# Loads, modulation and first projection reordered at the start of an eight-core hybrid SSM and attention layer

### Which function is being tuned?

```python
mod  = SiLU(cond) @ w_mod + b_mod        # shift1, scale1, gate1, shift2, scale2, gate2
xm   = rmsnorm(x, g) * (1 + scale1) + shift1
u, q, k, v, gate_s, gate_a = split(xm @ w_in)
# SSM: per direction d and group, 64 complex states, scanned over time
lam_bar = exp(lam * dt)
b_bar   = ((lam_bar - 1) / lam) * B
h       = scan(lam_bar, b_bar @ u);  y += real(C @ h)
...
merged = sigmoid(gate_s) * S + sigmoid(gate_a) * A;  x += gate1 * (merged @ w_out)
xm2 = rmsnorm(x) * (1 + scale2) + shift2;  x += gate2 * conv_ffn(xm2)
```

### What does the change do?

- SyncE: the constants are loaded in another order; the load of `ssmb` (B of both directions) is gone from the start, since B now comes with C in one load per round (`ssmbc`). Each direction has a slab buffer of its own (PS0, PS1).
- A slab has 85 columns a group where it had 117: Ba and Bb are no longer in it. The factor (lam_bar - 1)/lam is multiplied into L7re and L7imS instead.
- GpSimd waits for the third token block before it issues the first weight.
- w_mod's 16 blocks come in pairs (shift rows, scale rows) through three buffers; the fourth takes w_u's first block. TensorE computes a pair, ScalarE adds the bias, VectorE makes the gain, and both apply it to two rows of xm. From the third pair on, TensorE waits for ScalarE's bias of two pairs before.
- u's first two tiles are accumulated in six PSUM banks row by row as rows of xm appear, ahead of the barrier. TensorE's order in the first SSM round is shifted by one to two u tiles.
- The norm's 1/sqrt is Ln and Exp on ScalarE where it was Sqrt on ScalarE and a reciprocal on VectorE.

```diff
-for _nm, _n in (("L7re", 8), ("L7imS", 8), ("LCreS", 8), ("LCim", 8), ("Ba", 16), ("Bb", 16), ("cb", 16), ("sb", 16), ("ca", 10),
+for _nm, _n in (("L7re", 8), ("L7imS", 8), ("LCreS", 8), ("LCim", 8), ("cb", 16), ("sb", 16), ("ca", 10),
                 ("sa", 10), ("rho", 1)):
...
-    worder = [("wmod", b) for b in range(16)] + [("wu", b) for b in range(4)]
+    worder = [("wmod", b) for p in range(8) for b in (p, 8 + p)]
+    worder.insert(8, ("wu", 0))
+    worder += [("wu", b) for b in range(1, 4)]
...
+    wslot, wprev, last = {}, {}, {}
+    for i, w in enumerate(worder):
+        wslot[w] = i % NS if i >= 17 else 3 if w[0] == "wu" else (i - (i > 8)) % 3
+        wprev[w] = last.get(wslot[w])
+        last[wslot[w]] = w
+    assert [wslot[w] for w in (("wupa", 20), ("wupb", 20), ("wupa", 21), ("wupb", 21))] == [0, 1, 2, 3]
 
     def weights(nm, b, k):
         n = int(np.prod(IN_SPECS[nm][2:]))
-        return wbuf[windex[nm, b] % NS][:, :n].rearrange("p (k n) -> p k n", k=k)
+        return wbuf[wslot[nm, b]][:, :n].rearrange("p (k n) -> p k n", k=k)
 
     def wsem(nm, b):
-        return "w%d" % (windex[nm, b] % NS)
+        return "w%d" % wslot[nm, b]
 
     def pool_weights(e, lo, hi):
         for i in range(lo, hi):
             nm, b = worder[i]
             n = int(np.prod(IN_SPECS[nm][2:]))
-            if i >= NS:
-                e.wait_ge(*at("pe_lin", ("w",) + worder[i - NS]))
-            e.dma_start(out=wbuf[i % NS][:, :n], in_=din[nm][b].rearrange("p k n -> p (k n)")).then_inc(
-                *done("w%d" % (i % NS), (nm, b), by=16))
+            if wprev[nm, b]:
+                e.wait_ge(*at("pe_lin", ("w",) + wprev[nm, b]))
+            e.dma_start(out=wbuf[wslot[nm, b]][:, :n], in_=din[nm][b].rearrange("p k n -> p (k n)")).then_inc(
+                *done(wsem(nm, b), (nm, b), by=16))
...
-    PS = tile("PS", NG * NSLAB)
...
+    PS = [tile("PS%d" % d, NG * NSLAB) for d in range(2)]
...
-    cslab = [tile("cslab%d" % i, 2 * GC * 16) for i in range(2)]
+    cslab = [tile("cslab%d" % i, 4 * GC * 16) for i in range(2)]
...
-    CONST0 = (("cond", cond_f), ("bmod", bmod), ("gvec", gvec), ("sgn", sgn), ("ssmp", ssmp_t), ("psw", psw_f), ("mmask", mmask))
+    CONST0 = (("ssmp", ssmp_t), ("cond", cond_f), ("sgn", sgn), ("bmod", bmod), ("gvec", gvec), ("psw", psw_f), ("mmask", mmask))
 
     def sp_start(e):
         for nm, t in CONST0:
@@ -408,48 +414,87 @@
         for bi in range(4):
             e.dma_start(out=x3[:, :, bi * 320:(bi + 1) * 320], in_=din["xT"][:, :, bi * 320:(bi + 1) * 320]).then_inc(
                 *done("ld_x0%d" % bi, "x", by=16))
-            if bi == 1:
-                e.dma_start(out=ssmb_t, in_=din["ssmb"][0].rearrange("p a n -> p (a n)")).then_inc(*done("ld_b", 0, by=16))
         for d in range(2):
             e.wait_ge(*at("pre_dve", (d, "end")))
-            e.dma_start(out=slab_T[d].rearrange("q p n -> p q n"), in_=PS3).then_inc(*done("st_slab", d, by=16))
-            if d == 0:
-                e.dma_start(out=ssmb_t, in_=din["ssmb"][1].rearrange("p a n -> p (a n)")).then_inc(*done("ld_b", 1, by=16))
-        e.wait_ge(*at("st_slab", 1))
+            e.dma_start(out=slab_T[d].rearrange("q p n -> p q n"), in_=PS3[d]).then_inc(*done("st_slab", "all", by=16))
+        e.wait_ge(*at("st_slab", "all"))
 
     def pool_consts(e):
         e.dma_start(out=ident_b, in_=din["ident"]).then_inc(*done("const_b", "all", by=16))
         e.dma_start(out=psw_b, in_=din["psw"]).then_inc(*done("const_b", "all", by=16))
-
-    psm = bank(0)
-
-    def pe_mod_a(e, b):
-        if b == 0:
+        e.wait_ge(*at("ld_x02", "x"))
+
+
+    def pair_bank(p):
+        return bank(7 if p % 2 else 0)
+
+    def pe_pair(e, p):
+        if p == 0:
             e.wait_ge(*at("scb", "all"))
-        e.wait_ge(*at(wsem("wmod", b), ("wmod", b)))
-        wv = weights("wmod", b, 16)
-        for mi in range(2):
-            ci = b * 2 + mi
-            for k in range(16):
-                mm = e.matmul(psm[:, ci * 2:ci * 2 + 2], lhsT=wv[:, k, mi * 128:(mi + 1) * 128], rhs=scv[:, k, :],
-                              start=(k == 0), stop=(k == 15))
-        mm.then_inc(*done("pe_lin", ("w", "wmod", b)))
+        if p >= 2:
+            e.wait_ge(*at("modv", p - 2))
+        for h, b in enumerate((p, 8 + p)):
+            e.wait_ge(*at(wsem("wmod", b), ("wmod", b)))
+            wv = weights("wmod", b, 16)
+            for mi in range(2):
+                c0 = h * 4 + mi * 2
+                for k in range(16):
+                    mm = e.matmul(pair_bank(p)[:, c0:c0 + 2], lhsT=wv[:, k, mi * 128:(mi + 1) * 128], rhs=scv[:, k, :],
+                                  start=(k == 0), stop=(k == 15))
+            mm.then_inc(*done("pe_lin", ("w", "wmod", b)))
+
+    nring = Banks(book, psum, [1, 2])
 
     def pe_norm1(e, bi):
         if bi == 0:
             e.wait_ge(*at("ones", "all"))
         sq3 = sq_t.rearrange("p (k t) -> p k t", k=16)
-        ps = ring.take(e, "n1_act", ("rt", bi))
+        ps = nring.take(e, "n1_act", ("rt", bi))
         e.wait_ge(*at("n1_act", ("sq", bi)))
         for k in range(16):
             mm = e.matmul(ps[:, :320], lhsT=ones_b, rhs=sq3[:, k, :], start=(k == 0), stop=(k == 15))
         mm.then_inc(*done("n1_pe", bi))
 
+
+    def u_bank(m, ti):
+        return 1 + 3 * m + ti
+
+    def pe_u_rows(e, p):
+        if p == 0:
+            nring.cleared(e, (1, 2))
+            e.wait_ge(*at(wsem("wu", 0), ("wu", 0)))
+        wv = weights("wu", 0, 16)
+        for k in (2 * p, 2 * p + 1):
+            e.wait_ge(*at("xm_dve" if k % 2 == 0 else "xm_act", k))
+            for m in range(2):
+                for ti, (t0, n) in enumerate(TB):
+                    mm = e.matmul(bank(u_bank(m, ti))[:, :n], lhsT=wv[:, k, m * 128:(m + 1) * 128], rhs=xm3[:, k, t0:t0 + n],
+                                  start=(k == 0), stop=(k == 15))
+                    if k == 15 and m == 1 and ti == 2:
+                        mm.then_inc(*done("pe_lin", ("wu", m, ti), ("w", "wu", 0)))
+                    elif k == 15:
+                        mm.then_inc(*done("pe_lin", ("wu", m, ti)))
+
     def pe_start(e):
-        for b in range(16):
-            pe_mod_a(e, b)
-            if b in (4, 6, 10, 12):
-                pe_norm1(e, (4, 6, 10, 12).index(b))
+        pe_norm1(e, 0)
+        pe_norm1(e, 1)
+        pe_pair(e, 0)
+        pe_pair(e, 1)
+        pe_norm1(e, 2)
+        pe_norm1(e, 3)
+        for p in range(2, 7):
+            pe_pair(e, p)
+        for p in range(6):
+            pe_u_rows(e, p)
+        pe_pair(e, 7)
+        pe_u_rows(e, 6)
+        pe_u_rows(e, 7)
+        for m in range(2):
+            for ti in range(3):
+                (wring, ring)[m].held[u_bank(m, ti)] = ("ev_act", ("wu", m, ti))
...
+                place["ev_act", ("wu", m, ti)] = u_bank(m, ti)
+        wring.held[0] = ("modv", 6)
+        ring.held[7] = ("modv", 7)
 
     def act_norm1(e, bi):
         e.wait_ge(*at("ld_x0%d" % bi, "x"))
@@ -459,26 +504,32 @@
             *done("n1_act", ("sq", bi)))
         e.wait_ge(*at("n1_pe", bi))
         if bi >= 1:
-            e.wait_ge(*at("n1_dve", ("rstd", bi - 1)))
-        e.activation(out=rt_t, in_=ring.of("n1_act", ("rt", bi))[:, :320], func=ACT.Sqrt, scale=1.0 / D, bias=EPS).then_inc(
+            e.wait_ge(*at("n1_dve", ("xn", bi - 1)))
+        e.activation(out=rt_t, in_=nring.of("n1_act", ("rt", bi))[:, :320], func=ACT.Ln, scale=1.0 / D, bias=EPS).then_inc(
             *done("n1_act", ("rt", bi)))
+        e.wait_ge(*at("n1_act", ("rt", bi)))
+        e.activation(out=rt_t, in_=rt_t, func=ACT.Exp, scale=-0.5).then_inc(*done("n1_act", ("rstd", bi)))
 
     def dve_norm1(e, bi):
         xb = x3[:, :, bi * 320:(bi + 1) * 320]
-        e.wait_ge(*at("n1_act", ("rt", bi)))
-        if bi >= 1:
-            e.wait_ge(*at("n1_dve", ("xn", bi - 1)))
-        e.reciprocal(out=rs_t, in_=rt_t).then_inc(*done("n1_dve", ("rstd", bi)))
-        e.wait_ge(*at("n1_dve", ("rstd", bi)))
-        e.tensor_tensor(out=xb, in0=xb, in1=rs_t.unsqueeze(1).broadcast_to([128, 16, 320]), op=ALU.mult).then_inc(*done("n1_dve", ("xn", bi)))
-
-    def dve_modv_a(e):
-        e.wait_ge(*at("const0", "all"))
-        e.wait_ge(*at("pe_lin", ("w", "wmod", 15)))
-        e.tensor_tensor(out=modv3[:, 0:32, :], in0=psm[:, 0:64].rearrange("p (c t) -> p c t", t=2),
-                        in1=bmod[:, 0:32].unsqueeze(2).broadcast_to([128, 32, 2]), op=ALU.add).then_inc(*done("modv", "A"))
-        e.wait_ge(*at("modv", "A"))
-        dve_gain(e, a1v, 16, 0, "A")
+        e.wait_ge(*at("n1_act", ("rstd", bi)))
+        e.tensor_tensor(out=xb, in0=xb, in1=rt_t.unsqueeze(1).broadcast_to([128, 16, 320]), op=ALU.mult).then_inc(*done("n1_dve", ("xn", bi)))
+
...
+    def act_pair(e, p):
+        e.wait_ge(*at("pe_lin", ("w", "wmod", 8 + p)))
+        for h in range(2):
+            for mi in range(2):
+                ci = 16 * h + 2 * p + mi
+                c0 = h * 4 + mi * 2
```

(187 more changed lines are left out.)

### Where does the old version spend its time?

The page is one execution under the profiler, slowest core; times in us unless marked ns, Lnnn a source line. Parts: engine busy times, 40 slices in busy tenths (PEclk is TensorE's granted clock), DMA queues, the critical chain, the costliest instruction groups (busy, mean ns, idle before and its releaser), DMA issues.

```text
span 2565.7 us, 39737 instructions; the slowest of 8 cores (2555.5 to 2565.7 us)
## 1 busy us (share of the span) xinstructions
PE 2193.6 (85%) x14474; PEld 1245.0 (49%) x14474; DVE 1415.1 (55%) x2310; ACT 713.6 (28%) x1257; POOL 156.2 (6%) x206
## 2 busy tenths in 40 slices
PE   0226999999999177999996999999999999999994
PEld 0113555555555155455553555555555555555552
DVE  3754488889888277455346555555555554111114
ACT  1213234334433177433115222222222221000001
POOL 0000000000000190000000000000000000000000
PEclk9977999999999599999998999999999999999997
DMA  9994688888889860777961333332333325433334
GB/s 170 219 204 125 151 185 188 179 187 186 181 195 182 202 147 2 193 182 199 256 165 47 66 66 66 56 60 52 64 66 66 66 48 155 98 68 57 63 63 174
DMA packets 112925, 327.17 MB, mean 128 GB/s; under 512 B 20960, under 2 KB 73568, under 8 KB 94944
## 3 DMA queue, kind: packets, MB, share of 16 engines
q0 software_dynamic: 26064, 169.95, 38.4%
q1 hardware_dynamic: 86672, 154.68, 19.2%
HBM read 427.54 MB, written 66.98 MB: 193 GB/s over the span
## 4 chain that ended last, share of the span: by engine, by line
PE 73%; DVE 15%; DMA 5%; issue 4%; ACT 1%; another core or an unknown queue 1%; DVEq 1%; SPq 0%; ACTq 0%
PE psum L1659 29%; PE psum L1742 15%; PE psum L712 10%; PE psum L1451 7%; PE psum L768 3%; PE psum L1472 2%; PE psum L1476 2%; DMA aux<-sg_T 1%; DMA Qq<-qk_T 1%; DMA mmask_f<-mmask 1%; PE psum L1343 1%; DVE x L1797 1%; DVE pre_t L534 1%; DVE x L1624 1%
## 5 line engine op out<-in xcount | busy, mean ns | idle before, releaser
L1659 PE MATMUL psum<-xm,wbuf 128*128 128x512 bf16 (+1 forms) x4128 | 746.0, 344 | 4.7 <-DVE accA L1698 4.7
L1659 PEld LDWEIGHTS psum<-xm,wbuf 128*128 128x128 bf16 x4128 | 404.3, 98 | 346.5 <-issue 7.4
L712 PE MATMUL psum<-xm,wbuf 128*128 128x480 bf16 (+1 forms) x2112 | 408.6, 350 | 2.6 <-ACT stage L735 2.5
L1742 PE MATMUL psum<-act,wd 128*128 128x480 bf16 (+1 forms) x2112 | 380.9, 344 | 0.0
L712 PEld LDWEIGHTS psum<-xm,wbuf 128*128 128x128 bf16 x2112 | 206.1, 99 | 176.7 <-issue 19.3
L1742 PEld LDWEIGHTS psum<-act,wd 128*128 128x128 bf16 x2112 | 206.7, 98 | 174.0
L1547 DVE SCALAR_TENSOR_TENSOR x<-psum,modv,x 128x384 f32<-128x384 f32 (+1 forms) x192 | 75.6, 435 | 348.6 <-PE psum L1742 266.1
L1674 ACT ACTIVATE accB<-psum,convb_f,convw_f 128x1280 f32<-128x1280 f32 x44 | 62.4, 1418 | 310.3 <-PE psum L1659 310.3
L735 ACT ACTIVATE stage<-psum 128x480 f32<-128x480 f32 x132 | 69.3, 525 | 276.1 <-PE psum L712 263.5
L1451 PE MATMUL psum<-msrc,wbuf 128*128 128x480 bf16 (+1 forms) x768 | 138.6, 344 | 2.1 <-DVE msrc L1577 2.1
L1674 ACT ACTIVATE accA<-psum,convb_f,convw_f 128x1280 f32<-128x1280 f32 x44 | 62.4, 1418 | 265.7 <-PE psum L1659 263.6
(11 more groups left out here) (260 smaller groups left out, 2804.8 us busy)
## 6 DMA issues: line engine op xcount, KB each, us to landing
wbuf<-wmod POOLq DMA_DIRECT2D x48, 1024.0 KB, 13.3
wbuf<-wupa POOLq DMA_DIRECT2D x22, 1024.0 KB, 8.0
wbuf<-wupb POOLq DMA_DIRECT2D x22, 1024.0 KB, 8.0
wd<-wdown POOLq DMA_DIRECT2D x32, 704.0 KB, 6.3
sg_T<-stage SPq DMA_DIRECT2D x64, 240.0 KB, 7.5
aux<-sg_T SPq DMA_DIRECT2D x64, 240.0 KB, 3.8
x_t<-xT SPq DMA_DIRECT2D x4, 2560.0 KB, 67.7
x<-xT SPq DMA_DIRECT2D x16, 640.0 KB, 32.3
```

What stands on the lines that cost most here:

```text
L712: mm = e.matmul(ps[:, :n_], lhsT=wv[:, k, mi * 128:(mi + 1) * 128], rhs=xm3[:, k, t0:t0 + n_], start=(k == 0), stop=(k == 15))
L1659: mm = e.matmul(psum[:, base + t0:base + t0 + n], lhsT=wv[w][:, k, mi * 128:(mi + 1) * 128], rhs=xm2v[:, k, t0:t0 + n], start=(k == 0), st ...
L1742: mm = e.matmul(banks[ti][:, :n], lhsT=wv[:, k, :], rhs=act3[:, half * 22 + k, t0:t0 + n], start=(half == 0 and k == 0), stop=(half == 1 a ...
```

### What were the times without the change?

| | us |
|---|---|
| median of three runs | 2582.64 |
| lowest, highest | 2565.36, 2864.64 |
| profiled execution: its own time | 2567.23 |
| span of its slowest core (core 2) | 2565.7 |
| TensorE busy in the span | 2193.6 (85%) |
| VectorE busy in the span | 1415.1 (55%) |
| ScalarE busy in the span | 713.6 (28%) |

### What did the forecast say?

VectorE and the loads were taken to bound the first 238 us. Ending u's first two tiles about 14 us earlier, less some given back by the first round's tables, counted as 10 us: 2567 to 2557 us, range 2525 to 2585.

### What happened to the run time?

Run time stayed within half a per cent, up by 0.42%.

The changed kernel takes 2582.39 us (median of 20 runs, lowest 2573.55); the kernel before, timed beside it, 2569.25 us (median of 20, lowest 2565.36). The ratio is 1.0042, with a 95% interval of 1.0025 to 1.0058: 0.42% slower, about 11 us. In some executions of either kernel one die or both run at a lower granted clock and take longer; the ratio leaves these out, so it is not the quotient of the two medians. The profiled execution took 2577.74 us, its slowest core (core 1) spans 2575.8 us.

A forecast was written before the change was run, and what follows sets the result against it.

The forecast's parts named there:

- VectorE's chain: Start stage: it gets shorter through earlier constants, no slab-store wait and no reciprocals; third block normalised at about 153 us.
- The standing weight queue: Start stage: TensorE's third pair needs ScalarE's bias, behind VectorE's third normalisation; seven w_mod blocks in, queue still until about 155 us.
- The end of u's first two tiles: End of the start stage: near 224 us, about 14 us earlier than 237.7 us.
- Ten blocks at 5.9 us each: Weight loads from about 155 us: nine of w_mod and w_u's first, the last landing near 214 us.
- the tail: After the last block: bias, gain, two rows applied and last row matmuls, partly at a low clock, some 10 us.
- TensorE is nearly full from there on, so what counts is when they end: After u's first two tiles, 237.7 us before: TensorE nearly full, so their end time now is what counts.
- some 4 us given back for the first round's tables: First round on TensorE: tables one u tile later in its order give some back; 10 us counted from about 14.
- The way to slower that the forecast named: Start stage: second slab store and late tokens slow ten blocks to nearly 10 us each; tiles near 263, time about 2590 us.
- If the queue did not stand still, some 50 us would be gained: Start stage: the case without the weight queue's standstill, gaining some 50 us.

### Why was the prediction wrong?

**The direction was wrong, the start stage was nearly right.** Forecast were 2557 us and a gain of about 10; measured was a loss of 0.42% (interval 0.25 to 0.58), about 11 us. The time lies inside the stated range of 2525 to 2585 us, but that range holds times on both sides of the kernel before. VectorE's chain went as forecast: the third token block was normalised at 147.5 us (forecast 153).

**The standing weight queue: right.** The forecast said that TensorE's third pair of modulation blocks must wait for ScalarE's bias of the first pair, which ScalarE reaches only after VectorE's third normalisation, and that the weight queue stands still until then. GpSimd waited 78.8 us; blocks went on at 151 us (forecast 155). With the bias of only two pairs moved ahead of ScalarE's other work the kernel took 0.9901 of the time before (0.9876 to 0.9926), 36 us less than as changed. So this wait is the larger price of the change; but the forecast had counted it, and it is not what made a gain into a loss.

**The end of u's first two tiles: nearly right.** Forecast was 224 us, measured 231.1 on the slowest core, before 237.7; averaged over the cores the gain was 4.8 us where 14 were forecast. Ten blocks at 5.9 us each from 155 us on were to land by 214 us. The 24 MB behind this price are 23 blocks, so the same row gives 6.2 us; measured were 68 us for the ten, from 151 to about 219 us. The other term that was too small is the tail, put at 10 us: TensorE's order puts 14.9 us of row matmuls (72, at a mean granted clock of 0.69 from 200 to 220 us) ahead of the last modulation pair, so that it came to the tenth block only at 223.6 us, and two applied rows and 18 matmuls follow it.

**"TensorE is nearly full from there on, so what counts is when they end": this step failed.** It took the stage behind the barrier as unchanged, but for some 4 us given back for the first round's tables. Ten blocks were counted up to the last modulation block, and the blocks behind them were not followed. In the kernel before, all of w_u had been issued by 162 us, and the DMA engines were busy for 0.62 and 0.10 of the time in the 8 us from 222 and from 230 us, when SyncE fetched the first slab and stored u. In the changed kernel three 1 MB blocks are issued from 224.9 to 232.2 us, SyncE's slabs, constants and u stores follow from 231.4 us, and the DMA engines are busy for 0.9 of the time and more until 252 us. The first u store took 18.3 us where such stores took 2.7 (median), the two eviction buffers stayed full, and TensorE stood 11.3 us; its next 80 matmuls took 16.4 us, at a granted clock of 0.63 from 255 to 262 us, where 96 took 17.3 before. On the slowest cores a lead of 6.6 us became a lag of 9.3 us at the first fill matmul (the first of the projections that fill TensorE during the SSM rounds), which is nearly all of the 11 us at the end.

**The main cause of the loss is this collision of late weight loads with the barrier's first transfers, worth about 14 us.** With two of the blocks left out (u's last four tiles were then computed with what the buffers still held) the stores landed in 5.8 us, the first fill started 7 to 18 us earlier than as changed, core by core, and the kernel took 0.9986 of the time before (0.9972 to 0.9999), 14 us less than as changed. Averaged over the eight cores, the stretch from the end of u's first two tiles to the first fill was 54.8 us before, 69.2 as changed and 56.9 with the two blocks left out. It was 69.4 with ScalarE's bias moved ahead, so the collision is there whether the weight queue stands long or not: the blocks are late because their buffers come free only with TensorE's last modulation pair and with the end of u's first two tiles. An order that frees them earlier was not tried. Two attempts to treat the wait alone did not settle it: with four eviction buffers TensorE's early wait vanished, but one core waited 21.2 us further on for a staging buffer, and the ratio was 1.0025 (1.0001 to 1.0050); with the blocks held back until two stores had landed, the next store took 29.0 us and the ratio stayed at 1.0040.

The Trainium skill says in "DMA: Bandwidth & Descriptors", section "Issuing engines are not separate DMA queues", that transfers issued from different engines share the same 16 DMA engines and interleave. The trace agrees: GpSimd's blocks and SyncE's store are such a pair, at 18.3 us against 2.7.

**The way to slower that the forecast named was another.** It had the second slab store and late tokens slowing the ten blocks. The second slab store landed in 9.3 us while the weight queue stood, and the ten blocks took 6.8 us each, not nearly 10. That transfers slow each other on shared DMA engines was right; the place was one stage further on.

**"If the queue did not stand still, some 50 us would be gained": tested in part only.** Easing the longest standstill, from 78.8 to 35.7 us, gained 25 us on the kernel before (0.9901) and 36 us on the changed one, with the collision still in it. What a queue without any standstill would give was not tried.

### What carries over to other kernels?

When a change moves the moments at which prefetch buffers come free, follow the blocks behind the last one that you count: they can land in the next stage, beside transfers that ran nearly alone before. A wait at a buffer is a symptom: here further buffers and a hold moved the cost, and only fewer bytes at that moment removed it. And where an in-order engine frees a prefetch buffer indirectly (here a few bias instructions of ScalarE, 1.3 us for two pairs), put that work ahead of long waits.

### What did the runs show of the hardware?

- A 320 KB store to DRAM landed in 2.1 to 5.3 us in the kernel before, with at most one 1 MB load in flight on another queue. It took 18 to 29 us with two to four such loads in flight (18.3 as changed, 21.9 with four eviction buffers, 19.5 with the bias moved ahead, 29.0 with the blocks held back). Beside one such load it also took 11.8 and 11.7 us, on the slowest core with four buffers. Constants of 64 and 32 KB took 18 us in the changed kernel's stretch (2.9 and 4.0 us before).
- Eight cores with the same program do not pay alike for such a collision: with four eviction buffers the spans of one execution ran from 2553.7 to 2590.1 us (2555.5 to 2565.7 in the kernel before), and the metric sees only the longest.
